# A decoder layer with 16 experts: another order of loads at the opening, of ring slots at the first expert, and of the work after the last one

## What was changed

At the opening all four x blocks are loaded ahead of the first weight tile, that tile is rounded behind x block 2 instead of ahead of it, and ten filler transposes follow block 3 in place of three and eight. At the first expert, gate takes ring slots 2 to 5 and up slots 0 to 3; h is stored ahead of the load of the third up matrix; the last rest of gate 0 and the weights of the router are made in another order. At the last expert, down 14 runs ahead of up 15; up 15 is made in two halves of the columns, so that u is formed, turned and split in halves inside up 15 and the last down, and each half of the last down's rows is used for both column halves. The last expert's rows are no longer gathered for the prompt tokens: TensorE adds them to y_a by a product with a weighted one-hot (share_tok), in PSUM, and y_b is gathered from the other 15 experts alone. Only the samples still read the stored rows. The third pass of the normalisation of blocks 0 to 2 becomes a scaling on ScalarE and an addition on GpSimd; block 3 keeps it on VectorE, in halves. VectorE's final work moves into the branch.

```diff
-RING_AT = {"gate": (0, 1, 2, 3), "up": (4, 5, 0, 1), "down": (2, 3, 4, 5), "last": (0, 1, 2, 3)}
+RING_AT = {"gate": (0, 1, 2, 3), "up": (4, 5, 0, 1), "down": (2, 3, 4, 5), "last": (0, 1, 2, 3), "gate0": (2, 3, 4, 5), "up0": (0, 1, 2, 3)}
...
+            if second:
+                return (ps.done["up"], (t - 1) * CH + i + 1)
+            if last and kind == "up":
+                return (ps.done["gate"], t * CH + i + 3) if i < 2 else (ps.done["down"], t * CH + i - 1)
             if last:
-                return (ps.done["up"], t * CH + CH) if i < 2 else (ps.done["down"], t * CH + i - 1)
+                return (ps.done["down"], t * CH + i + 3) if i < 2 else (ps.done["up"], t * CH + i)
...
             load_x(1)
-            load(0, N_S1, in_v, s1_roles[0])
             load_x(2)
             load_x(3)
+            load(0, N_S1, in_v, s1_roles[0])
             load(1, N_S1 + 1, in_v, s1_roles[1])
...
             expert_load(first, 2, TURN[2], "gate")
+            h_out()
             expert_load(first, 2, TURN[2], "up")
-            h_out()
...
+                pool.wait_ge(slots_ready, 4)
                 pool.wait_ge(first.stored, 16 * E)
+                fetch(y_b, slot_ready, y_b_in, y_rows[0:(E - 1) * C, :])
                 pool.wait_ge(first.half_stored, 32)
-                fetch(y_b, slot_b, y_b_in, y_rows[0:E * C, :])
                 fetch_samples(sy_b, 2, y_b_in, y_rows[0:E * C, :])
+            for b in range(3):
+                pool.wait_ge(std2_ready, (5, 8, 9)[b])
+                pool.tensor_tensor(y_b[:, b, :], y_a[:, b, :], ln2_rows[:, 1, :], ALU.add).then_inc(added, 1)
...
-                if b == 2:
+                if b == 3:
                     round_w(0, 0, 0)
...
-            rounded_parts(first, "gate", 0, 0, 0, free=range(CH))
+            rounded_parts(first, "gate", 0, 0, 0, free=range(CH), chunks=(0, 1, 2), opening=True)
+            rounded_parts(first, "up", 0, 0, 0, free=(0, 1), chunks=(0, 1), opening=True)
...
+                    if ps is first:
+                        if h == 0:
+                            act.wait_ge(end_mm, 2)
+                            act.activation(share_hi[:], pr[1][0:C, 1, :], ACT.Copy).then_inc(end_act, 1)
+                        act.activation(y_last_hi[:, cols], work[0][0:C, h, :], ACT.Copy).then_inc(end_act, 1)
...
+                    if m == E - 1:
+                        use = uses[last_s] + (m - 1) // 3
+                        rounded_parts(ps, "down", last_s, use, t - 1, chunks=(0, 1), slots="up")
+                        u_in(ps, t - 1)
+                        rounded_parts(ps, "down", last_s, use, t - 1, chunks=(2, 3), slots="up")
+                        gate_silu(ps, t)
+                        rounded_parts(ps, "up", s, uses[s] + m // 3, t, slots="down")
+                        rows_out(ps, t - 1)
+                        return
...
+                act.activation(wide(y_b[:, b, :]), z_tile[b][:], ACT.Square, bias=agg[:, s, 1:2],
+                               accum_out=agg[:, s, 2:3]).then_inc(std2_ready, 1)
...
+            def scaled(b):
+                act.wait_ge(var_ready, (3, 5, 6)[b])
+                act.activation(y_a[:, b, :], y_a[:, b, :], ACT.Copy, scale=agg[:, b % 2, 3:4]).then_inc(std2_ready, 1)
...
-                if b >= 2:
+                if b == 3:
                     pe.wait_ge(x_split, 2)
-                    for _ in range(3 if b == 2 else 8):
+                    for _ in range(10):
...
+                    if m == E - 1:
+                        product(ps, "gate", s, t, x_hi_t, x_lo_t, lambda h: pr[0][0:C, 0, :], 1, chunks=(0, 1))
+                        turn_u(ps, t - 1)
+                        product(ps, "gate", s, t, x_hi_t, x_lo_t, lambda h: pr[0][0:C, 0, :], 1, chunks=(2, 3))
+                        down(ps, (m - 1) % 3, t - 1, slots="up")
+                        pe.wait_ge(ps.u_ready, t * 2 + 2)
+                        up_last(ps, t, 0, x_hi_t, x_lo_t)
+                        pe.wait_ge(ps.silu_ready, t + 2)
+                        up_last(ps, t, 1, x_hi_t, x_lo_t, (0, 1))
+                        turn_u_part(ps, t, 0)
+                        up_last(ps, t, 1, x_hi_t, x_lo_t, (2, 3))
+                        return
...
+                down_last(ps, t, 0, 0)
+                turn_u_part(ps, t, 1)
+                down_last(ps, t, 1, 0)
+                down_last(ps, t, 0, 1)
+                if ps is first:
+                    pe.wait_ge(end_dve, 3)
+                    for b in range(4):
+                        mm = pe.transpose(pr[1][0:C, 1, b * P:(b + 1) * P], share_tok[:, b, :], ident[:])
+                    mm.then_inc(end_mm, 1)
...
+            def share_last():
+
+                def part(b, h):
+                    n = slice(b * P, (b + 1) * P)
+                    cols = slice(h * D // 2, (h + 1) * D // 2)
+                    pe.matmul(z_tile[b][:, h, :], ident[:], y_a[:, b, cols], start=True, stop=False)
+                    for w, y in ((share_hi, y_last_hi), (share_lo, y_last_hi), (share_hi, y_last_lo)):
+                        mm = pe.matmul(z_tile[b][:, h, :], w[:, n], y[:, cols], start=False, stop=y is y_last_lo)
+                    return mm
...
+            def gated_part(ps, t, part):
+                dve.wait_ge(ps.silu_ready, t + 2)
+                dve.wait_ge(ps.done["up"], t * CH + (CH if part else 1))
+                cols = slice(part * 256, (part + 1) * 256)
+                dve.tensor_tensor(u[:, cols], silu[:, cols], pr[0][0:C, 1 - part, 0:256], ALU.mult).then_inc(ps.u_ready, 1)
...
-                low_parts(ps, "gate", 0, n0, (3,) if ps is first else range(CH))
+                if ps is first:
+                    pick_weights()
...
+                        tokens_low(ps, 0, t)
                         if ps is first:
-                            pick_weights()
-                        tokens_low(ps, 0, t)
+                            low_parts(ps, "gate", 0, n0, (3,), opening=True)
+                        low_parts(ps, "up", 0, n0, (0, 1), opening=True)
...
+                    if m == E - 1:
+                        low_parts(ps, "down", last_s, t - 1, (0, 1), slots="up")
+                        u_low(ps, t - 1)
+                        low_parts(ps, "down", last_s, t - 1, (2, 3), slots="up")
+                        low_parts(ps, "up", s, t, slots="down")
+                        return
...
+                low_parts(ps, "down", 0, t, (0,), last=True)
+                gated_part(ps, t, 0)
+                low_parts(ps, "down", 0, t, (1,), last=True)
+                u_low_last(ps, t, 0)
+                gated_part(ps, t, 1)
+                low_parts(ps, "down", 0, t, (2,), last=True)
+                u_low_last(ps, t, 1)
+                low_parts(ps, "down", 0, t, (3,), last=True)
                 if ps is first:
                     spread_samples()
+                    share_marks()
+                    partials(16)
...
+            def share_marks():
+                to_end = Tally(dve, end_dve, 2)
+                do(dve.tensor_tensor(share_tok[:], rep(iota, 1, 4), posm[:, 0:4, TURN[E - 1]:TURN[E - 1] + 1].to_broadcast([P, 4, C]), ALU.is_equal))
+                do(dve.tensor_scalar(s_w1[:], s_ps[:], float((E - 1) * C), None, ALU.is_ge))
+                step(dve.tensor_tensor(s_pos[:, 0, :], s_t[:], s_ps[:], ALU.subtract))
+                do(dve.tensor_tensor(share_tok[:], share_tok[:], rep(s_wb[:, 0:4], 2, C), ALU.mult), to_end)
+                do(dve.tensor_tensor(s_wm[:], s_wb[:], s_w1[:], ALU.mult))
+                step(dve.tensor_tensor(s_pos[:, 0, :], s_pos[:, 0, :], s_w1[:], ALU.mult))
+                do(dve.tensor_tensor(s_wm[:], s_wb[:], s_wm[:], ALU.subtract))
+                step(dve.tensor_tensor(s_pos[:, 0, :], s_pos[:, 0, :], s_ps[:], ALU.add))
+                do(dve.tensor_copy(slot_ready[:], s_pos[:, 0, :]), to_slots)
...
+                def summed_up(b):
...
+                    dve.wait_ge(y_b_in[b], 16)
+                    dve.wait_ge(end_mm, b + 3)
+                    step(dve.scalar_tensor_tensor(z_tile[b][:], wide(y_b[:, b, :]), s_wm[:, b:b + 1], z_tile[b][:], ALU.mult, ALU.add,
+                                                  accum_out=agg[:, s, 0:1]))
...
+                    out = z_tile[3][:] if b == 3 else wide(y_a[:, b, :])
+                    dve.wait_ge(std2_ready, (1, 3, 6, 10)[b])
+                    do(dve.scalar_tensor_tensor(out, z_tile[b][:], agg[:, s, 1:2], wide(ln2_rows[:, 0, :]), ALU.add, ALU.mult))
...
+                    if b < 3:
+                        do(dve.reciprocal(agg[:, s, 3:4], agg[:, s, 3:4]), to_var)
+                        return
+                    do(dve.reciprocal(agg[:, s, 3:4], agg[:, s, 3:4]))
+                    settle()
+                    for h in range(2):
+                        cols = slice(h * D // 2, (h + 1) * D // 2)
+                        do(dve.scalar_tensor_tensor(y_a[:, 3, cols], z_tile[3][:, h, :], agg[:, s, 3:4], ln2_rows[:, 1, cols], ALU.mult,
```

(47 more changed lines are left out.)

323 lines of the change are left out of this document (186 added, 137 removed).

## What the kernel has to compute

```python
m = W_o(sum_i sigmoid(G_i x) * branch_i(x))      # three convolutional branches, columns of one w_in
h = layer_norm(ALPHA * x + m)
# grouped top-2 router, 16 experts: gates is zero but for two experts of each token
for e in range(16):
    u = silu(h @ w_gate[e]) * (h @ w_up[e])      # 1024 -> 512
    f = f + gates[:, e:e + 1] * (u @ w_down[e])  # 512 -> 1024
y = layer_norm(ALPHA * h + f)
```

## The kernel as it stood

| | us |
|---|---|
| median of three runs | 1043.49 (1043.27 to 1047.28) |
| the profiled execution | 1045.49 |
| its span, first to last instruction | 1043.7 |
| TensorE busy | 995.5 (95%) |
| VectorE busy | 793.7 (76%) |
| ScalarE busy | 473.4 (45%) |
| GpSimd busy | 372.5 (36%) |

### One profiled run, no edit

One profiled execution on the slowest core, in us unless ns is written; L12 is line 12 of the kernel. 1 busy time (PEld: TensorE's weight loads), 2 busy tenths in 40 slices (PEclk: granted clock), 3 DMA queues, 4 the chain that ended last, 5 costly groups with the idle time before them and its releaser, 6 DMA issues.

```text
span 1043.7 us, 19526 instructions
## 1 busy us (share of the span) xinstructions
PE 995.5 (95%) x7236; PEld 902.5 (86%) x7236; DVE 793.7 (76%) x965; ACT 473.4 (45%) x665; POOL 372.5 (36%) x275
## 2 busy tenths in 40 slices
PE   7999999999999999999999999997999999999980
PEld 7999999999999998999999999985677777777750
DVE  2598889888989995653444498247789898989986
ACT  4232323222222244334442323442788787878753
POOL 2444444443454770454545454321200000000362
PEclk9999999999999999999999999998999999999995
DMA  7432333333232221233235523647999999999574
GB/s 210 126 100 86 95 89 92 91 89 95 85 101 82 80 80 51 79 120 100 80 95 161 187 81 97 246 167 268 381 372 391 378 391 381 388 385 394 185 254 164
DMA packets 163399, 190.51 MB, mean 183 GB/s; under 512 B 6675, under 2 KB 114195, under 8 KB 163340
## 3 DMA queue, kind: packets, MB, share of 16 engines
q1 hardware_dynamic: 156619, 177.65, 49.9%
q0 software_dynamic: 3008, 10.55, 3.2%
q10 hardware_dynamic: 3729, 1.75, 0.7%
HBM read 179.16 MB, written 11.76 MB: 183 GB/s over the span
## 4 chain that ended last, share of the span: by engine, by line
PE 57%; issue 25%; POOL 13%; DVE 3%; DMA 1%; ACT 1%; POOLq 0%; DVEq 0%
PE pr L998 27%; PE pr L1191 16%; POOL w_lo L565 12%; PE work L1191 8%; PE work L1167 1%; PE work L1081 1%; PE pr L1217 1%; DMA y_b<-y_rows,slot_b 1%; PE work L1210 1%; DVE y_a L1815 0%; DVE y_b L1811 0%; DVE w_gate_lo L1552 0%; DMA hs<-h_rows,ids 0%; PE work L1108 0%; PE work L1057 0%
## 5 line engine op out<-in xcount | busy, mean ns | idle before, releaser
L565 POOL TENSOR_TENSOR w_lo<-raw,w_hi 128x512 fp32r<-128x512 f32 x208 | 297.4, 1451 | 335.6 <-ACT w_hi L690 335.6
L998 PE MATMUL pr<-x_hi,w_hi 128*128 128x260 f32 x1264 | 255.0, 283 | 0.2 <-POOL w_lo L565 0.2
L998 PE MATMUL pr<-x_hi,w_lo 128*128 128x260 f32 x1264 | 254.7, 283 | 0.0
L998 PE MATMUL pr<-x_lo,w_hi 128*128 128x260 f32 x1264 | 254.3, 283 | 0.0
L694 ACT ACTIVATE ev<-pr 128x520 f32<-128x520 f32 x96 | 58.1, 605 | 374.3 <-PE pr L998 374.3
L998 PEld LDWEIGHTS pr<-x_hi,w_hi 128*128 128x128 f32 x1264 | 194.9, 189 | 0.5 <-POOL w_lo L565 0.4
L998 PEld LDWEIGHTS pr<-x_hi,w_lo 128*128 128x128 f32 x1264 | 194.9, 188 | 0.0
L998 PEld LDWEIGHTS pr<-x_lo,w_hi 128*128 128x128 f32 x1264 | 194.4, 188 | 0.0
L1374 DVE SCALAR_TENSOR_TENSOR work<-b_pad,par,work 128x512 f32<-128x512 f32 x224 | 148.1, 745 | 0.0
L690 ACT ACTIVATE w_hi<-raw 128x512 fp32r<-128x512 f32 x208 | 119.0, 624 | 5.9 <-DMA raw<-in_w_in_dram 3.5
L602 POOL DMA_INDIRECT hs<-h_rows,ids x15 | 19.2, 1283 | 250.9 <-DVE ids L1648 239.5
(11 more groups left out here) (342 smaller groups left out, 1711.5 us busy)
## 6 DMA issues: line engine op xcount, KB each, us to landing
raw<-in_w_in_dram SPq DMA_DIRECT2D x80, 512.0 KB, 3.7
w_gate<-in_expert_w_gate_dram SPq DMA_DIRECT2D x16, 2048.0 KB, 14.8
w_up<-in_expert_w_up_dram SPq DMA_DIRECT2D x16, 2048.0 KB, 14.6
w_down<-in_expert_w_down_dram SPq DMA_DIRECT2D x16, 2048.0 KB, 13.0
y_rows<-y_out SPq DMA_DIRECT2D x15, 384.0 KB, 13.0
raw<-in_w_a_out_dram SPq DMA_DIRECT2D x8, 512.0 KB, 3.7
raw<-in_w_c_out_dram SPq DMA_DIRECT2D x8, 512.0 KB, 3.7
raw<-in_w_b_out_dram SPq DMA_DIRECT2D x8, 512.0 KB, 3.7
```

Source lines behind the costliest of these rows:

```text
L565: pool.tensor_tensor(w_lo[:, slot, k], raw[:, slot, k], w_hi[:, slot, k].bitcast(F32), ALU.subtract).then_inc(w_split, 1)
L998: mm = pe.matmul(pr[slot][:, h, 0:HALF], w[:, slot, k, :], x[:, k, h * HALF:(h + 1) * HALF], start=(k == 0 and w is w_hi and x is hi), sto ...
```

## Timing with the edit

The kernel now needs 0.65% less time.

The changed kernel takes 1038.84 us (median of five runs, 1038.15 to 1041.95), the kernel before 1046.05 (five runs, 1043.27 to 1047.47). The ratio is 0.9935, with a 95% interval of 0.992 to 0.995: 6.8 us of 1043.5, where 9.0 were forecast. The profiled execution took 1038.15 us with a span of 1036.4; its span is 7.3 us shorter than that of before. The forecast time of 1034.5 stood on three runs of the kernel before, with a median of 1043.49; five runs give 1046.05. So 2.6 of the 4.3 us by which 1038.84 lies above 1034.5 lie in that median, and 1038.84 is inside the prediction's 1030.5 to 1042 but outside the forecast's own 1032 to 1037.

A forecast was written before the change was run, and what follows sets the result against it. TensorE, busy almost without a gap, was taken as the bound, with idle time only in the first experts and last 30.0 us. Opening 0, first experts -5.5 and tail -3.6 gave -9.1, so 1034.5 us; range 1030.5 to 1042.

The forecast's parts named there:

- Opening, 0: Opening: first product 1.0 us sooner but not kept, as sb_tok lands unchanged; 0, bounds -1.0 and +2.2 us.
- First experts, -5.5: First experts: earlier gather, faster gate 0 and less stall at gate 1, together -5.5 us; bounds -2 and -6.5.
- (a): First experts: h stored ahead of w_up, so the ids set the first gather's start; -1.6 us.
- (b): First experts, gather landing to end of gate 0: TensorE at 2.4 GHz instead of 1.2; 7.2 us, -1.8.
- (c): First experts: new ring slots let gate 1's first chunk be rounded sooner; 0.5 us of stall left, -2.2.
- The rival that the gather meets the w_up load: First experts: first gather slowed behind the w_up load, 7.2 us giving 1039.2 or 12.8 giving 1044.9; chance 0.18.
- The later experts, 0: Later experts: order and TensorE's pace kept, loads prefetched two experts ahead, so an earlier start takes from a reserve.
- Last expert and (d): Last expert 0 by itself; tail start (d): first gather of y_b at 1016.3 for 1017.81, -1.5 us.
- the sign that VectorE waits for landings and not for TensorE: Tail: expected sign that VectorE waits for gather landings; the prediction was wrong if VectorE waits for sums.
- (e): Tail, VectorE: 10 passes, 1.5 us small steps and 1.6 us wait for ScalarE, 15.9 for 18.0, -2.1 us.
- (f): Tail, TensorE's sums: eight parts of 1.16 us each, hidden under VectorE's cover; cost 0.
- The rival's 1.2 GHz: Tail: TensorE's sums become the bound at 1.2 GHz after idling, 2.3 us a part, 1038.8 us; chance 0.10.

The follow-up runs named there:

- The run with more bytes: Changed kernel with 0.39 MB more to move per expert, a copy of 96 rows of h within HBM; span 1048.1 us.
- the run with the moved steps: Changed kernel with VectorE's small end steps moved ahead of the last down product; span ends 61.4 us after up 14 starts.
- the run without y_a's row: Changed kernel without the fp32 product adding y_a's row in TensorE's sums; VectorE ends 21.13 us after the last product, for 21.47.
- the three things: Changed kernel with earlier weight loads, VectorE's small steps and partials moved ahead, and an early ScalarE square root; 1039.73 us, ratio 0.9933.

## Looking back

### Why the prediction was nearly right, and what it had wrong

**Opening, 0: off by half a microsecond.** The first product came at 14.00 for 13.75. sb_tok's landing neither stayed nor moved with its issue; it lay between 25.8 and 27.5 in all traces, so the stage came out between the forecast and the lower bound. The wait for it, expected to grow to 1.4 us and to end at 27.5, was 0.46 us and ended at 26.87.

**First experts, -5.5: right, -5.0.** (a) is exact. (b) is 0.5 short: from the landing to gate 0's first product it took 1.84 for 1.6, and its 24 products 5.84 for 5.57; the clock did as forecast. (c) holds, with the remaining stall at VectorE's one-hot (739.93), as the step said. The rival that the gather meets the w_up load is out: 4.08 us.

**The later experts, 0: the step that failed.** "An earlier start takes from a reserve" is true, but the reserve was taken for the weights'. What runs out first is the single y_out, whose store waits behind the loads in SyncE's queue. It cost some 0.4 us in this profile, and in the run with the old opening up 1 to up 14 took 235.75, 4.0 more than before. It does not come in every run: with the same loads the stage also took 232.4 without a waiting copy, at a period of 17.89 whose difference from before's 17.85 is as little explained as the 0.02 here. It is the largest part of the difference between the two profiled runs of the changed kernel: 234.09 and 232.42 for this stage, 1038.6 and 1036.4 for the span. The run with more bytes shows the mechanism. The prediction could have read it from before's own trace, where the landing of the store grew from 10.3 to 16.3 us.

**Last expert and (d), -1.5: -2.0, with errors that cancel in part.** VectorE's s_idx came 0.4 later against up 14 than put there. GpSimd's branch cost nothing, so the first gather started 3.4 sooner against up 14 and not 1.5:

```profile
L681 POOLq COMPARE_BRANCH  x1: 50/50/50, 1008.3 to 1008.3; - x1
...
L695 POOLq EVENT_SEMAPHORE  x1: 17/17/17, 1008.5 to 1008.5; - x1
```

Taking VectorE's 2.9 us for GpSimd's was the mistake. The Trainium skill (Advanced Engine Details and Errata, Control Flow Timing) gives a compare-and-branch about 108 ns; the trace has 50 ns for the instruction and 0.2 us to the next one, so on GpSimd the figure is near. Then the gather took 5.6 us to land for 4.5. What lengthened it, and GpSimd's first two issues (1.75 and 2.39), stays open: VectorE's work did not do it in the run with the moved steps. And the first sum started 0.3 us behind that landing, released by TensorE's first block (1015.52 above): the sign that VectorE waits for landings and not for TensorE did not come true.

**(e) -2.1: -1.3.** The ten passes are there. The wait for ScalarE is 0.76 for 1.6, the small steps are 3.0 for 1.5 (16.73 - 12.8 - 0.76 - 0.15).

**(f) 0: right in what it said of the cover, wrong in size.** A part takes 1.55 us for 1.16. The eight fp32 products of the earlier trace rows are four, with two records each, as L1369 shows: one product a part in the code, "x2" in the row. One of 512 columns takes 1.55 - 3 x 0.23 = 0.86 us. The Trainium skill's four passes (FP8 and Floating Point Precision, TensorE Precision Notes) are an estimated 4 x 512 columns at 2.4 GHz, 0.85 us: the trace agrees, and the two passes read from the earlier trace rows were a misreading. The cover held but for 0.3 us, by the run without y_a's row. The rival's 1.2 GHz did not come in the changed kernel, but it did in that run. (By its own 1.16 us a part the prediction's block 3 is done at 1025.8, not 1026.4; nothing hangs on it.)

**Left out:** the last stores, +0.75. GpSimd's last addition does end with block 3, as forecast, but its store is then issued within 1.0 us of the last two. That the three share the transfer is likely and not shown.

### What to carry to other kernels

Before a start is moved forward in a stage whose transfers take all its time, list every transfer that someone waits for in the same queue: here the first to bind was a small store with a single buffer behind large loads, and not a load with its long prefetch, and its landing time, growing from expert to expert in the kernel before, was the sign. Read the price of a jump, an issue or a wait for each engine from that engine's own rows. After an edit at the end, look at what the engine does from its second step on: a first step moved ahead is given back if the rest is one dense run or waits for another.

### What the runs showed of the hardware that was not expected

From the branch to the next instruction the same jump over a long untaken part took 0.2 us on GpSimd, 2.9 on VectorE, and on ScalarE 3.6 in the changed kernel (1012.7 to 1016.28) and 4.8 with the three things (1014.1 to 1018.95); with the common case placed right behind the branch it took none. A store of 384 KB behind weight loads landed up to 16.3 us after its issue, late enough in the changed kernel to stop a stage in which the loads themselves were never waited for. Work taken out of TensorE made the rest slower, in the one run that did it: without the fp32 products it idled 0.83 us longer, its granted clock was 0.50 behind that, and a rounded product took 0.43 us for 0.23. An fp32 product leaves two records in the trace.
